# Adding each expert block's rows to the output by an accumulating indirect DMA instead of a final combine stage

## The chip, the cores and the metric

The kernel runs on one core of one Trainium2 chip. The metric is the device time of one execution in microseconds. Before the change the median of three runs is 2886.19 us (2883.3 to 2888.64).

## What is computed

The reference is a two-layer backbone over 1024 latent tokens of width 1024 (and 256 context tokens, which only layer 0 carries on). Each layer is a mixing stage followed by a mixture of experts with 16 experts, of which each token uses two:

```python
_, eidx = lax.top_k(jnp.where(emask, sel, -jnp.inf), TOP_K)
w = jnp.take_along_axis(aff, eidx, axis=1)
w = w / jnp.sum(w, axis=-1, keepdims=True)
...
def expert_block(args):
    xb, e = args
    return (jax.nn.silu(xb @ w_gate[e]) * (xb @ w_up[e])) @ w_down[e]
...
return jnp.zeros_like(h).at[tok_s].add(y[dest] * gate_s[:, None])
...
x_lat = x_lat + g2 * f_lat
```

The change touches the last layer (layer 1): there `x_lat + g2 * f_lat`, for the 1024 latent tokens, is the output. `g2` is one row of 1024 numbers, the same for all tokens; the weight `gate_s` is one number for each token and each of its two experts. All data are float32.

## The kernel before, in words

The kernel is a sequence of phases. A phase allocates its tiles and semaphores, runs a block with one instruction stream for each engine, then clears its semaphores and has all engines wait at a barrier (`Phase.__exit__`, lines 96 to 99). The phases of the last layer's mixture of experts are, in order:

**output_odd** (L2181) ends the mixing stage. For each of 8 tiles of 128 tokens it stores the residual stream to the DRAM tensor `x_d` (L2226) and the normed rows, which the experts read, to `h_d` (L2228).

**route** (L2417) picks the two experts of each token. SyncE's queue (SP) issues six loads of small constants, then, already here, the raw weights that the experts need first: gate and up of expert 0 (2 x 2 MB), down of expert 0 (2 MB), gate and up of expert 1 (2 x 2 MB). VectorE (DVE) works through a chain of some 70 small steps; each is followed by a wait on its own semaphore (`chain`, L73). The tokens of an expert are laid out in blocks of 128 slots, every expert padded to whole blocks, at most 32 blocks. Near the end of the chain DVE writes `in_block` (which block each token goes to, times the token's number, L2554 to L2560) and `in_lane` (which slot); TensorE multiplies the two, 16 products that are accumulated into `ps_slots` (128 x 33, L2587); DVE casts that to `slots`, the table of the token number in each slot of each block (L2567).

**experts** (L2612) runs over 16 experts and, for each, over its blocks. The program of an engine is a loop over pairs of experts with a loop over blocks inside; the counts are read from a table at run time. In one *turn*, for block n of expert e, the engines do this:

- TensorE (PE): the gate product into `ps_g` and the up product into `ps_u` (24 matmuls each, because each float32 operand is split into a high and a low part and three products are kept), the transposes of the rows of block n+1, then `lower(n-1)` (L2879): the down product of the block before, 24 matmuls into the two halves `ps_y[0]` and `ps_y[1]`; then, once `h` is there, the transposes of `h`, which the next turn's `lower` needs.
- ScalarE (ACT): Silu; at an expert's last block the high parts of the next expert's gate and up weights (`split_gu`, four pieces); the high part of the transposed rows; `lowered(n-1)` (L2742): `ps_y[0]` into the first half of the tile `y`; the high part of `h`; `store(n-1)` (L2748): it waits for both halves of `y` and issues a plain DMA of the 512 KB tile to block n-1 of the DRAM tensor `y_d`; at an expert's first block the high parts of its down weights (`split_d`, two pieces).
- DVE: the low parts of all of these, `h = silu * up` (L2835), and in `lowered(n-1)` (L2820) `ps_y[1]` into the second half of `y`.
- GpSimd (POOL): `fetch(n+1)` (L2689): it copies one column of `slots` to `at` (L2697) and issues an indirect DMA that gathers the 128 rows of the next block from `h_d` (L2701).
- SP: the next experts' raw weights, as their buffers come free (L2675).

There is one tile `y`. Both halves of `lowered(n)` wait until the store of block n-1 has landed (`y_out`); at the start a dummy store to `spare_d` (L2786) gives the first value. POOL waits for the last store before the phase ends (L2716).

**combine** (L2922) is the last phase. SP loads the gate row, spread over 128 partitions, and the 8 tiles of `x_d`. POOL issues 16 indirect gathers, for each tile of tokens the rows of its first and second expert from `y_d` (L2951). ACT weighs the first (L2958); DVE adds the weighted second (L2969), multiplies by the gate row (L2971) and adds to x (L2974), in halves of 512 columns; SP stores each half tile to the output (L2944).

Layer 0 uses the same route and experts, and its `y_d` is gathered by the stage that follows.

Of the kernel before, what the change touches and what calls it, by code (L numbers as in the profile page):

```python
# [24 lines left out]
F32 = mybir.dt.float32  # L25
# [27 lines left out]
WIN_ROWS = 8  # L53

# [2126 lines left out]
def output_odd(nc, k, w):  # L2181
# [4 lines left out]
    with Phase(nc, "ou1") as ph:  # L2186
# [18 lines left out]
        with nc.Block() as block:  # L2205

            @block.sync
            def _(sp):
# [177 lines left out]
def moe(nc, k, keep, l, t, nt):  # L2386
# [4 lines left out]
    k.slots = keep.enter_context(nc.sbuf_tensor(f"slots{l}", [P, max_blocks(nt) + 1], I32))  # L2391
    with Phase(nc, f"mw{l}") as ph:
# [24 lines left out]
def route(nc, k, l, nt, raw, lower, count, token, lane_row, block_row, ada_w, ada_b):  # L2417


    with Phase(nc, f"ro{l}") as ph:  # L2420
# [22 lines left out]
        in_block = ph.sb("in_block", [P, 2 * nt, most])  # L2443
# [7 lines left out]
        ps_slots = ph.ps("ps_slots", [P, most])  # L2451
# [6 lines left out]
        with nc.Block() as block:  # L2458
# [28 lines left out]
            def _(dve):  # L2487
# [66 lines left out]
                step(tt(in_block[:, :, :], bc(base[:, :, :].rearrange("p j t -> p (j t)"), 2, most), bc(block_no[:, :], 1, 2 * nt), ALU.is_equal))  # L2554
# [12 lines left out]
                step(nc.vector.tensor_copy(k.slots[:, :], ps_slots[:, :]))  # L2567
# [44 lines left out]
def experts(nc, k, l, raw, nt):  # L2612
# [5 lines left out]
    with Phase(nc, f"ex{l}") as ph:  # L2618
# [9 lines left out]
        y = ph.sb("y", [P, D])  # L2628
        ps_x = [ph.ps(f"ps_x{i}", [P, 4, P]) for i in range(2)]
# [41 lines left out]
        with nc.Block() as block:  # L2671

            @block.sync
            def _(sp):
                def one(e, p):  # L2675
# [12 lines left out]
            def _(pool):  # L2688
# [14 lines left out]

                nc.gpsimd.memset(y[:, 0:512], 0.0).then_inc(y_read[0], 1)
# [3 lines left out]
                fetch(0, True)  # L2708
                count = [None]

                def one(e, p, n):
                    count[0] = per_block(pool, e, lambda n, head, at_last: fetch(n + 1))

                for_experts(pool, one)
                pool.wait_ge(S["x_in"], 16 * count[0] + 16)
# [3 lines left out]
            def _(act):  # L2719
# [22 lines left out]
                def lowered(n):  # L2742

# [4 lines left out]
                def store(n):  # L2748
                    for i in range(2):
# [50 lines left out]
            def _(dve):  # L2800
# [19 lines left out]
                def lowered(n):  # L2820
                    dve.wait_ge(y_full[1], n + 1)
# [26 lines left out]
                nc.vector.memset(y[:, 512:], 0.0).then_inc(y_read[1], 1)  # L2848
                split_gu(0, 0, 0)
# [70 lines left out]


def combine(nc, k, l, nt):  # L2922


    with Phase(nc, f"co{l}") as ph:
        gate = ph.sb("gate", [P, D])
        x = [ph.sb(f"x{i}", [P, D]) for i in range(nt)]
        y = [[ph.sb(f"y{j}{i}", [P, D]) for i in range(nt)] for j in range(2)]
        gate_in = ph.sem("gate_in")
        x_in = [ph.sem(f"x_in{i}") for i in range(nt)]  # L2930
        y_in = [[ph.sem(f"y_in{j}{i}") for i in range(nt)] for j in range(2)]
        weighed, mixed, gated, done, out = (ph.sem(n) for n in ("weighed", "mixed", "gated", "done", "out"))
        with nc.Block() as block:  # L2933

            @block.sync
            def _(sp):
                sp.dma_start(gate[:, :], k.mod_d[l, 0, G2 * D:(G2 + 1) * D].partition_broadcast(P)).then_inc(gate_in, 16)
                for i in range(nt):
# [173 lines left out]
```

## Time and profile before

| | |
|---|---|
| median of three runs | 2886.19 us |
| the profiled execution | 2879.77 us, span 2878.0 us |
| PE busy | 2376.4 us, 83% of the span |
| DVE busy | 1561.4 us, 54% |
| ACT busy | 995.0 us, 35% |
| POOL busy | 577.9 us, 20% |
| DMA | 538.28 MB, mean 187 GB/s |
| blocks in the last layer | 23 (as many copies into `y`) |

The span runs from the first to the last instruction of the profiled execution. An engine is busy while an instruction of its own runs; waits, branches and the issue of DMAs are not counted. The number in brackets behind a timeline row is the idle time of the engine before it, with what ended that. Times of day (such as 2820.21) are microseconds from the start of the span. The names of the profile carry the phase in front: `ro_` is route, `ex_` experts, `co_` combine, `mw_` the raw weights. SPq, ACTq and POOLq are instructions of those engines' queues, among them the issue of a DMA.

### The profile page before, as it was taken

The numbers are of one execution on the slowest core, as the hardware profiler recorded it, in microseconds if no ns is written. First come the engines' busy times: TensorE is split into PE (matmuls) and PEld (weight loads), VectorE is DVE, ScalarE is ACT, GpSimd is POOL, SyncE is SP. The second block draws the span as 40 slices with busy tenths as digits, with TensorE's granted clock in tenths as the row PEclk, the third lists the DMA queues.
The fourth block names the chain that finished last, engine by engine and source line by source line (L and its number), as shares of the span: only waits on it lengthen the run. The fifth ranks groups of instructions, "written<-read, shape, count | busy, mean of one in ns | idle before, by whom it ended". The sixth has DMA issues, their size and how long they took to land. (4 is left out here: it accounts for less than half of the span.)

```text
span 2878.0 us, 31588 instructions
## 1 busy us (share of the span) xinstructions
PE 2376.4 (83%) x10611; PEld 1760.7 (61%) x10612; DVE 1561.4 (54%) x2095; ACT 995.0 (35%) x1313; POOL 577.9 (20%) x557
## 2 busy tenths in 40 slices
PE   5399969989895569999995878995997848999991
PEld 0278846656563158888884656763665737888770
DVE  2245554344433255665563878974773245577755
ACT  1122234333332044554452221123652114565541
POOL 0233314541111010000001434221413311000002
PEclk9999979999997679999997889997999969999995
DMA  9312144564332966766654763337853256687946
GB/s 385 122 45 63 37 169 151 169 178 113 92 81 89 416 224 234 281 257 244 233 204 155 248 234 96 107 95 188 214 136 104 105 183 249 230 318 268 351 163 252
DMA packets 311284, 538.28 MB, mean 187 GB/s; under 512 B 112398, under 2 KB 157188, under 8 KB 305029
## 3 DMA queue, kind: packets, MB, share of 16 engines
q1 hardware_dynamic: 182928, 396.60, 39.6%
q0 software_dynamic: 22000, 75.07, 7.6%
q10 hardware_dynamic: 106244, 65.20, 7.5%
q8 instruction: 62, 1.02, 0.1%
q14 instruction: 50, 0.40, 0.0%
HBM read 432.88 MB, written 118.60 MB: 192 GB/s over the span
## 5 line engine op out<-in xcount | busy, mean ns | idle before, releaser
L2801 DVE TENSOR_TENSOR ex_gu_lo<-mw_gu,ex_gu_hi 128x2048 fp32r<-128x2048 f32 x128 | 287.3, 2287 | 84.0 <-ACT ex_gu_hi L2721 84.0
L2721 ACT ACTIVATE ex_gu_hi<-mw_gu 128x2048 fp32r<-128x2048 f32 x128 | 237.6, 1911 | 134.7 <-DVE ex_y L2848 127.2
L1797 PE MATMUL at_ps_o<-at_pT,at_v_one 128*128 128x512 f32 x336 | 178.7, 613 | 9.4 <-ACT at_total L1572 9.2
L2875 PE MATMUL ex_ps_g<-ex_gu_hi,ex_xT_hi 128*128 128x512 f32 x408 | 168.6, 413 | 17.4 <-DVE ex_xT_lo L2801 10.2
L2697 POOL TENSOR_TENSOR ex_at<-slots,ex_nil 128x1 int32<-128x1 int32 x53 | 16.2, 305 | 800.1 <-PE ex_ps_x L2869 799.8
L2875 PE MATMUL ex_ps_y<-ex_d_hi,ex_hT_hi 128*128 128x512 f32 x408 | 166.5, 408 | 9.1 <-DVE ex_d_lo L2801 7.7
L2801 DVE TENSOR_TENSOR ex_d_lo<-mw_d,ex_d_hi 128x2048 fp32r<-128x2048 f32 x64 | 143.8, 2288 | 53.4 <-ACT ex_d_hi L2721 53.4
L1560 ACT ACTIVATE at_pT<-at_ps_s 128x512 f32<-128x512 f32 x168 | 99.4, 594 | 207.4 <-PE at_ps_s L1790 207.3
L2875 PE MATMUL ex_ps_g<-ex_gu_lo,ex_xT_hi 128*128 128x512 f32 x408 | 164.0, 402 | 0.0
L2875 PE MATMUL ex_ps_g<-ex_gu_hi,ex_xT_lo 128*128 128x512 f32 x408 | 163.7, 401 | 0.0
L2875 PE MATMUL ex_ps_y<-ex_d_hi,ex_hT_lo 128*128 128x512 f32 x408 | 162.4, 398 | 0.0
L2875 PE MATMUL ex_ps_y<-ex_d_lo,ex_hT_hi 128*128 128x512 f32 x408 | 162.2, 398 | 0.0
L2875 PE MATMUL ex_ps_u<-ex_gu_hi,ex_xT_lo 128*128 128x512 f32 x408 | 161.5, 396 | 0.0
L2875 PE MATMUL ex_ps_u<-ex_gu_hi,ex_xT_hi 128*128 128x512 f32 x408 | 161.4, 395 | 0.0
L2875 PE MATMUL ex_ps_u<-ex_gu_lo,ex_xT_hi 128*128 128x512 f32 x408 | 161.4, 395 | 0.0
L1137 DVE SCALAR_TENSOR_TENSOR po_acc<-cv_yT,cv_taps,po_acc 128x512 f32<-128x512 f32 (+1 forms) x120 | 146.3, 1282 | 0.0
L2721 ACT ACTIVATE ex_d_hi<-mw_d 128x2048 fp32r<-128x2048 f32 x64 | 119.1, 1909 | 31.3 <-DVE ex_y L2823 22.7
L1678 DVE TENSOR_REDUCE at_mx<-at_ps_t 128x1 f32<-128x512 f32 (+1 forms) x168 | 108.5, 677 | 25.9 <-PE at_ps_t L1769 25.1
L1769 PE MATMUL at_ps_t<-k_both,at_q_both 128*128 128x512 f32 (+1 forms) x208 | 103.1, 560 | 20.4 <-DVE at_mx L1678 10.4
L2177 PE MATMUL at_ps_o<-at_pT,at_vo 128*128 128x512 f32 (+3 forms) x256 | 114.1, 527 | 1.2 <-ACT at_pT L2000 0.8
L2721 ACT ACTIVATE ex_xT_hi<-ex_ps_x 128x512 fp32r<-128x512 f32 x106 | 57.5, 595 | 160.5 <-PE ex_ps_x L2869 160.5
L2835 DVE TENSOR_TENSOR ex_sg<-ex_sg,ex_ps_u 128x512 f32<-128x512 f32 x51 | 34.8, 683 | 134.9 <-PE ex_ps_u L2875 134.9
(497 smaller groups left out, 5722.2 us busy)
## 6 DMA issues: line engine op xcount, KB each, us to landing
mw_gu<-in_moe_w_gate SPq DMA_DIRECT2D x32, 2048.0 KB, 10.8
mw_gu<-in_moe_w_up SPq DMA_DIRECT2D x32, 2048.0 KB, 15.7
mw_d<-in_moe_w_down SPq DMA_DIRECT2D x32, 2048.0 KB, 7.5
y_d<-ex_y ACTq DMA_DIRECT2D x51, 512.0 KB
mod_mod_w<-in_ada_w SPq DMA_DIRECT2D x24, 1024.0 KB, 11.1
ro_mod_w<-in_ada_w SPq DMA_DIRECT2D x24, 1024.0 KB, 19.7
edge_d<-rows_d ACTq DMA_DIRECT2D x64, 160.0 KB, 2.7
cw_w_hi<-hT_d SPq DMA_DIRECT2D x20, 512.0 KB, 5.3
```

The costliest lines, as they stand in the source:

```text
L1137: ins = nc.vector.scalar_tensor_tensor(dst, src, o.taps[:, c, t:t + 1], dst, ALU.mult, ALU.add)
L1560: nc.scalar.activation(pT[u % 3][:, :], ps_s[u % 3][:, :], ACT.Exp).then_inc(S["exp_done"], 1)
L1678: nc.vector.tensor_reduce(mx[:, heads[0]:heads[-1] + 1, c], src.rearrange("p (h t) -> p h t", t=size), AX.X, ALU.max).then_inc(read, 1)
L1769: mm = nc.tensor.matmul(flat[:, n * size:(n + 1) * size], q_both[i % 2][g][:, j * P:(j + 1) * P], k.k0_both[:, g, a:a + size], start=True, ...
L1797: nc.tensor.matmul(ps_o[:, :], v_one[:, kt, g:g + 2, :].rearrange("p a d -> p (a d)"), pT[u % 3][:, :], start=(u == plan.first[i, g]), sto ...
L2177: nc.tensor.matmul(ps_o[g][:, c0 * P:c1 * P], vo[h % 2][:, kt, :, :].rearrange("p a d -> p (a d)"), pT[s % 3][:, 0:n], start=(s == plan.fi ...
L2697: nc.gpsimd.tensor_tensor(at[:, :], slots[:, bass.ds(within(n, most), 1)], nil[:, :], ALU.add).then_inc(S["at_ready"], 1)
L2721: nc.scalar.activation(dst, src, ACT.Copy).then_inc(sem, 1)
L2801: sub = lambda dst, a, b, sem: nc.vector.tensor_tensor(dst, a, as_f32(b), ALU.subtract).then_inc(sem, 1)
L2835: nc.vector.tensor_tensor(h[:, :], sg[:, :], ps_u[:, :], ALU.mult).then_inc(S["h_ready"], 1)
L2875: mm = nc.tensor.matmul(out, a[:, c, :], b[:, c, cols], start=(c == 0 and j == 0), stop=(c == chunks - 1 and j == 2))
```

## The change

In the last layer no rows go to `y_d`, and `combine` is gone. `output_odd` stores the residual stream to the output itself. The route stage makes two more tables: `rows`, the row of the output for each slot (for empty slots 8192, beyond the last row), with one column of 8192 ahead, and `shares`, the weight of each slot. In the experts, DVE alone takes both halves of `ps_y` to `y`, and multiplies by the slot's share and by the gate row on the way. POOL, in each turn behind the gather of block n+1, waits until `y` holds block n-2, copies that block's column of `rows`, and issues an indirect DMA that adds the 128 rows of `y` to the output; rows out of bounds are skipped. The first of these, with the column of 8192 alone, stands for the dummy store. Then POOL copies the share column for DVE's next turn. After the loop POOL issues the last two. The gate row is loaded by SP's first DMA of the experts, and DVE waits for it before its first weight piece.

```diff
+NO_ROW = 1 << 13
...
@@ output_odd
-                    sp.dma_start(k.x_d[i * P:(i + 1) * P, :], x[i % 2][:, :]).then_inc(x_out[i % 2], 16)
+                    sp.dma_start(k.out[0, i * P:(i + 1) * P, :], x[i % 2][:, :]).then_inc(x_out[i % 2], 16)
...
@@ route
+        tables = 1 + l
+        in_block = ph.sb("in_block", [P, 2 * nt, tables * most])
...
+        ps_slots = ph.ps("ps_slots", [P, tables * most])
...
                 step(nc.vector.tensor_copy(tok_f[:, :], tok[:, 0:nt]))
+                if l == 1:
+                    step(ts(tok_f[:, :], tok_f[:, :], -float(NO_ROW), None, ALU.add))
                 for j in range(2):
-                    b = in_block[:, j * nt:(j + 1) * nt, :]
+                    b = in_block[:, j * nt:(j + 1) * nt, 0:most]
+                    if l == 1:
+                        step(tt(in_block[:, j * nt:(j + 1) * nt, most:], b, bc(k.weight[:, j, 0:nt], 2, most), ALU.mult))
...
                 dve.wait_ge(slots_full, 1)
-                step(nc.vector.tensor_copy(k.slots[:, :], ps_slots[:, :]))
+                if l == 1:
+                    step(ts(k.rows[:, 1:], ps_slots[:, 0:most], float(NO_ROW), None, ALU.add))
+                    step(ts(k.slots[:, :], k.rows[:, 1:], NO_ROW - 1, None, ALU.bitwise_and))
+                    step(nc.vector.tensor_copy(k.shares[:, :], ps_slots[:, most:]))
+                    step(nc.vector.memset(k.rows[:, 0:1], NO_ROW))
+                else:
+                    step(nc.vector.tensor_copy(k.slots[:, :], ps_slots[:, :]))
...
@@ experts, SP
+                if last:
+                    sp.dma_start(gate2[:, :], k.mod_d[l, 0, G2 * D:(G2 + 1) * D].partition_broadcast(P)).then_inc(gate_in, 16)
...
@@ experts, POOL
+                def take_share(n):
+
+                    nc.gpsimd.tensor_tensor(share[:, :], k.shares[:, bass.ds(within(n, most), 1)], zero[:, :], ALU.add).then_inc(share_ready, 1)
+
+                def add_rows(column, turns):
+
+                    for i in range(2):
+                        pool.wait_ge(y_read[i], turns)
+                    nc.gpsimd.tensor_tensor(row[:, :], k.rows[:, bass.ds(within(column, most), 1)], nil[:, :], ALU.add).then_inc(row_ready, 1)
+                    pool.wait_ge(row_ready, 1)
+                    pool.sem_clear(row_ready)
+                    pool.indirect_dma_start(k.out[0, :, :], bass.IndirectOffsetOnAxis(row[:, 0:1], 0), y[:, :], None,
+                                            bounds_check=nt * P - 1, oob_is_err=False, compute_op=ALU.add).then_inc(S["y_out"], 16)
...
+                def turn(n, head, at_last):
+                    fetch(n + 1)
+                    if last and not isinstance(n, int):
+                        add_rows(n - 1, n)
+                        take_share(n - 1)
...
+                if last:
+                    add_rows(count[0] - 1, count[0])
+                    take_share(count[0] - 1)
+                    add_rows(count[0], count[0] + 1)
...
@@ experts, ACT: lowered(n) and store(n)
+                    if last:
+                        return
...
-                for i in range(2):
-                    act.wait_ge(y_read[i], 1)
-                act.dma_start(k.spare_d, y[0:1, :]).then_inc(S["y_out"], 16)
+                if not last:
+                    for i in range(2):
+                        act.wait_ge(y_read[i], 1)
+                    act.dma_start(k.spare_d, y[0:1, :]).then_inc(S["y_out"], 16)
...
@@ experts, DVE
                 def lowered(n):
+                    if last:
+                        dve.wait_ge(share_ready, n + 1)
+                        for i in range(2):
+                            c = slice(i * 512, i * 512 + 512)
+                            dve.wait_ge(y_full[i], n + 1)
+                            if not i:
+                                dve.wait_ge(S["y_out"], 16 * n + 16)
+                            nc.vector.scalar_tensor_tensor(y[:, c], ps_y[i][:, :], share[:, 0:1], gate2[:, c], ALU.mult, ALU.mult).then_inc(y_read[i], 1)
+                        return
...
                 nc.vector.memset(y[:, 512:], 0.0).then_inc(y_read[1], 1)
+                if last:
+                    dve.wait_ge(gate_in, 16)
...
-def combine(nc, k, l, nt):
...
-            combine(nc, k, 1, LT)
```

## Rows read from the trace of the kernel before

**Rows 1.** The page: busy time of PE, and the chain that ended last, by engine.

```profile
PE 2376.4 (83%) x10611; PEld 1760.7 (61%) x10612; DVE 1561.4 (54%) x2095; ACT 995.0 (35%) x1313; POOL 577.9 (20%) x557
...
DVE 1%; DMA 1%; issue 0%; POOL 0%; DVEq 0%; PEldq 0%
```

**Rows 2.** Timeline from the last block's copy into `y` to the first instruction of `combine`.

```profile
2820.21 0.69 DVE L2823 COPY ex_y<-ex_ps_y 128x512 f32<-128x512 f32 x1 [8.72 <-PE ex_ps_y L2875]
2821.11 0.35 ACTq L2751 DMA_DIRECT2D y_d<-ex_y  x1
2827.21 0.34 SPq L2937 DMA_DIRECT2D co_gate<-mod_d  x1
```

**Rows 3.** Windows: PE, PEld, DVE, ACT, POOL busy us (instructions), clock, DMA share, GB/s.

```profile
2520.00:2540.00 20.00, 20.00 (x94) 16.30 (x93) 17.82 (x14) 15.48 (x14) 2.11 (x3) 1.00 0.54 198
2540.00:2560.00 20.00, 20.00 (x94) 16.27 (x93) 13.19 (x11) 9.57 (x10) 2.10 (x3) 1.00 1.02 390
...
2680.00:2700.00 20.00, 17.23 (x80) 13.61 (x79) 13.17 (x11) 12.45 (x10) 1.15 (x2) 1.00 1.02 378
2700.00:2720.00 20.00, 17.65 (x81) 13.90 (x80) 15.79 (x12) 12.87 (x12) 2.93 (x2) 1.00 0.87 322
```

**Rows 4.** Timeline of turns in mid-stage: DVE's copies into `y`, a weight piece, POOL's gather.

```profile
2509.02 0.68 DVE L2823 COPY ex_y<-ex_ps_y 128x512 f32<-128x512 f32 x1
...
2527.13 0.68 DVE L2823 COPY ex_y<-ex_ps_y 128x512 f32<-128x512 f32 x1
...
2534.84 4.49 DVE L2801 TENSOR_TENSOR ex_gu_lo<-mw_gu,ex_gu_hi 128x2048 fp32r<-128x2048 f32 x2
...
2502.34 0.28 POOL L2697 TENSOR_TENSOR ex_at<-slots,ex_nil 128x1 int32<-128x1 int32 x1 [16.17 <-PE ex_ps_x L2869]
2503.40 0.96 POOL L2701 DMA_INDIRECT ex_x<-h_d,ex_at  x1 [0.78 <-POOL ex_at L2697]
...
2538.57 0.81 POOL L2697 TENSOR_TENSOR ex_at<-slots,ex_nil 128x1 int32<-128x1 int32 x1 [15.99 <-PE ex_ps_x L2869]
```

**Rows 5.** Waits in the expert loop, 2385 to 2810: total us, times, longest.

```profile
DVE ex_d_lo L2801 <- ACT ex_d_hi L2721: 27.4, 15, 2.0
ACT ex_d_hi L2721 <- DVE ex_y L2823: 17.8, 7, 4.7
ACT ex_gu_hi L2721 <- DMA mw_gu<-in_moe_w_up: 7.6, 2, 5.1
```

**Rows 6.** Groups of instructions, 2280 to 2880: the scalar-tensor-tensor form on DVE.

```profile
L2969 DVE SCALAR_TENSOR_TENSOR co_y<-co_y,weight 128x512 f32<-128x512 f32 x16 | 11.9, 746 | 20.0 <-DMA co_y<-y_d,dest 20.0
```

**Rows 7.** DMA, 2400 to 2800: the stores' queue (share of 16 engines); landing of `co_y` gathers.

```profile
q10 hardware_dynamic: 3024, 11.01, 6.8%
...
DMA to landing us min/median/max: 8.7/17.3/20.9
```

**Rows 8.** Timeline of route's products and of the DVE steps around them.

```profile
2349.13 0.80 PE L2580 MATMUL ro_ps_before<-ro_upto,ro_ones 128*128 128x128 f32 x2 [1.49 <-POOL ro_upto L2604]
2349.72 0.45 PE L2581 MATMUL ro_ps_total<-ro_upto,ro_ones 128*128 128x16 f32 x2
...
2358.00 0.17 DVE L2555 CAST ro_tok_f<-ro_tok 128x8 f32<-128x8 int32 x1
2358.21 0.43 DVE L2560 TENSOR_TENSOR ro_in_block<-ro_in_block,ro_tok_f 128x264 f32<-128x264 f32 x1
2358.79 7.01 PE L2587 MATMUL ro_ps_slots<-ro_in_block,ro_in_lane 128*128 128x33 f32 x32 [8.62 <-DVE ro_in_block L2560]
```

**Rows 9.** Start of the experts: timeline, and the landing of `combine`'s gate load.

```profile
2367.27 0.48 DVE L2848 MEMSET ex_y<- 128x512 f32 x1 [1.17 <-PEq L99]
2370.10 8.90 DVE L2801 TENSOR_TENSOR ex_gu_lo<-mw_gu,ex_gu_hi 128x2048 fp32r<-128x2048 f32 x4 [2.34 <-ACT ex_gu_hi L2721]
2380.34 0.77 PE L2875 MATMUL ex_ps_g<-ex_gu_hi,ex_xT_hi 128*128 128x512 f32 x1 [5.13 <-DVE ex_xT_lo L2801]
...
co_gate<-mod_d SPq DMA_DIRECT2D x1, 512.0 KB, 4.3
```

More of the change, by code:

```diff
@@ L2442, in route @@
         base = ph.sb("base", [P, 2, nt])
-        in_block = ph.sb("in_block", [P, 2 * nt, most])
+        tables = 1 + l
+        in_block = ph.sb("in_block", [P, 2 * nt, tables * most])
         in_lane = ph.sb("in_lane", [P, 2 * nt, P])
@@ L2628, in experts @@
         y = ph.sb("y", [P, D])
+        last = l == 1
+        if last:
+            gate2, share, zero, row = ph.sb("gate2", [P, D]), ph.sb("share", [P, 1]), ph.sb("zero", [P, 1]), ph.sb("row", [P, 1], I32)
+            gate_in, share_ready, row_ready = ph.sem("gate_in"), ph.sem("share_ready"), ph.sem("row_ready")
         ps_x = [ph.ps(f"ps_x{i}", [P, 4, P]) for i in range(2)]
@@ L2748, in store @@
                 def store(n):
+                    if last:
+                        return
                     for i in range(2):
@@ L2848, in _ @@
                 nc.vector.memset(y[:, 512:], 0.0).then_inc(y_read[1], 1)
+                if last:
+                    dve.wait_ge(gate_in, 16)
                 split_gu(0, 0, 0)
@@ L2919, in _ @@
                 lower(total[0] - 1, NE - 1)
-def combine(nc, k, l, nt):
[L2925 to L2938, printed above, removed]
-                    sp.dma_start(x[i][:, :], k.x_d[i * P:(i + 1) * P, :]).then_inc(x_in[i], 16)
-                for i in range(nt):
-                    for half in range(2):
-                        c = slice(half * 512, (half + 1) * 512)
-                        sp.wait_ge(done, 2 * i + half + 1)
-                        sp.dma_start(k.out[0, i * P:(i + 1) * P, c], x[i][:, c]).then_inc(out, 16)
-                sp.wait_ge(out, 16 * 2 * nt)
-            @block.gpsimd
-            def _(pool):
-                for i in range(nt):
-                    for j in range(2):
-                        pool.indirect_dma_start(y[j][i][:, :], None, k.y_d,
-                                                bass.IndirectOffsetOnAxis(k.dest[:, j, i:i + 1], 0)).then_inc(y_in[j][i], 16)
-            @block.scalar
-            def _(act):
-                for i in range(nt):
-                    act.wait_ge(y_in[0][i], 16)
-                    nc.scalar.activation(y[0][i][:, :], y[0][i][:, :], ACT.Copy, scale=k.weight[:, 0, i:i + 1]).then_inc(weighed, 1)
-            @block.vector
-            def _(dve):
-                dve.wait_ge(gate_in, 16)
-                for i in range(nt):
-                    for half in range(2):
-                        n, c = 2 * i + half + 1, slice(half * 512, (half + 1) * 512)
-                        a, b = y[0][i][:, c], y[1][i][:, c]
-                        dve.wait_ge(weighed, i + 1)
-                        dve.wait_ge(y_in[1][i], 16)
-                        nc.vector.scalar_tensor_tensor(b, b, k.weight[:, 1, i:i + 1], a, ALU.mult, ALU.add).then_inc(mixed, 1)
-                        dve.wait_ge(mixed, n)
-                        nc.vector.tensor_tensor(b, b, gate[:, c], ALU.mult).then_inc(gated, 1)
-                        dve.wait_ge(gated, n)
-                        dve.wait_ge(x_in[i], 16)
-                        nc.vector.tensor_tensor(x[i][:, c], x[i][:, c], b, ALU.add).then_inc(done, 1)
```

13 lines of the change are left out of this document (10 added, 3 removed).

## The prediction

> **What bounds the kernel now.** I read the page first, then the end of the span, then the expert loop, then its start. The page gives PE 2376.4 us of the span, and a chain that ended last of one per cent DVE and one per cent DMA [rows 1]: that chain has no PE in it, so the end of the kernel is a stretch in which PE has nothing to do. The timeline shows it: the last block's copy into `y` ends at 2820.90, the store follows at 2821.11, the first instruction of `combine` comes at 2827.21 [rows 2], and the span ends at 2878.0. From the last copy to the end are 57.1 us, all of it on the path. The expert loop is another thing: there PE is busy for all 20.00 us of the windows, at clock 1.00, while DVE goes up to 17.82 [rows 3]. A turn takes 18.1 us, from one copy into `y` to the next (2509.02 to 2527.13) [rows 4]. PE falls short only at 2680 to 2720, by 2.77 and 2.35 us, where DMA is near 1 and ACT waits 7.6 us in all for weights [rows 3, 5]. So a microsecond taken off the end or put on the start counts in full; in the loop it counts only where PE is made to wait.
>
> **The end: what is removed.** The 57.1 us from the last copy to the end go, and the tail of the last add takes their place. The nearest thing to this tail is the store's: from the end of the copy to the first instruction of `combine` 6.3 us [rows 2], which hold the store's issue, its landing and the exits of the same two phases that the changed kernel still has to leave. To this come three extras. POOL stands where ACT stood: a copy of a column, a semaphore, then the issue, 1.06 us from the start of the one to the start of the other [rows 4], which is 1.1 us more than ACT's direct issue. Then POOL's issue itself is 0.96 us where ACT's was 0.35 [rows 2, 4], so 0.6. And the add has to read its destination. What an adding DMA costs the trace does not show: a store takes 6.8% of 400 us in 21 stores, that is 1.3 us of all 16 engines each [rows 7]. The add lies between nothing more (one stream, and empty slots skipped, which could even save a little) and 2.6 us more (the destination read and written as two further passes); I take 1.3, since queues are empty there and one more stream is read. A far upper bound is a row of `combine`: its gathers land 8.7 us after the issue at the least and 17.3 at the median [rows 7], but 16 of them stand behind each other. Sum: 6.3 + 1.1 + 0.6 + 1.3 = 9.3 us, and 57.1 - 9.3 = **47.8 us saved**.
>
> **The start: what is added.** Route is a serial chain, so its new steps count in full. Before the first product DVE has one more small step, 0.21 us (2358.00 to 2358.21), and one product of 128x264, 0.43 and a gap of 0.03 [rows 8]. Behind the products it has four steps in place of one, 3 x 0.21 = 0.6. The products become 66 columns wide: 32 records in 7.01 us are 0.219 us each with 33 columns, and two records with 128 columns take 0.59 (2349.13 to 2349.72), 0.295 each [rows 8]; 66 columns lie between, so 0 to 2.4 us, by a straight line 0.8. That is 2.1 us. In the experts DVE now waits for the gate row ahead of its first piece. SP issues that load as its first instruction there, at about 2367.2, where DVE's first stands (2367.27); the same load took 4.3 us to land in `combine` [rows 9], so 2371.5. DVE began its pieces at 2370.10, and PE's first product at 2380.34 waited for that DVE chain [rows 9]. So 1.4 us later; between a gain of 1.0 (ACT no longer waits for the memset of `y` ahead of its first piece) and a loss of 4, if the row has to wait behind the 10 MB of weights on the same queue. Together **3.5 us lost**.
>
> **The loop.** DVE gets two scalar-tensor-tensor instructions for one copy: 2 x 0.75 [rows 6] - 0.68 [rows 4] = 0.8 us a turn. What hides it: ACT no longer has to wait for DVE's copy before it goes on to the down weights (it issued the store), a wait of 17.8 us in 7 turns, and DVE waited 27.4 us in 15 turns for just those pieces [rows 5]; in the crowded turns DVE loses 0.8 and gets back up to 2.0. Without that cover it would cost 0.8 us in each of 22 turns. I take nothing. POOL's queue gets three small instructions and one DMA; behind them stands only the gather of the block after next, which isn't due until PE has done the next block's transposes, and POOL idles 16 us a turn [rows 4]. The moved write costs engine time: 1.3 us more for each add, as above. Where the queues are full and PE already waits, that is paid; I count the two turns of 2680 to 2720 [rows 3], **2.6 us lost**. The ends: -1 (empty slots skipped) and +21 (2.6 us in eight crowded turns).
>
> What an add has in hand: it may be issued 1.3 us after the second half of `y` is written, and must have landed when DVE, one turn later, wants to write `y` again; both writes take 1.5. So a landing of up to 18.1 - 1.3 - 1.5 = 15.3 us costs nothing in the steady state.
>
> **Sum.** -47.8 + 3.5 + 2.6 = -41.7 us. The profiled execution took 2879.8 us and would take 2838; it lies 6.4 below the median of the runs shown, so on that median 2886.2 - 41.7 = 2844.5 us.
>
> **Rivals.**
> *The adds don't land within a turn (slower).* Place: DVE's wait for `y_out` ahead of the first half of `y`; behind it in DVE's queue stand the low parts of `h`, of the down weights and of the next gate weights, and PE waits for these. A turn becomes landing + 2.8 us. The saving is used up at 41.7 / 22 = 1.9 us a turn, a landing of 17.2. At the gathers' longest, 20.9 [rows 7], a turn is 23.7: 22 x 5.6 = 123 lost, 2968 us. For it: row-wise DMAs in `combine` did take 17.3 at the median. Against: those were stacked, and in the loop one add is under way at a time. 0.06. A landing between 15.3 and 17.2 gives 2845 to 2886: 0.05 faster and 0.02 unchanged. POOL's part of the turn can grow: its 0.81 us copy at 2538.57 ended at 2539.38, just behind a DVE piece that ended at 2539.33, half of 4.49 us [rows 4]. If the copy ahead of an add is held like that for a whole piece, 2.2 us, the landing that costs nothing is 13.1 and the one that uses up the saving 15.0; 0.02 of the 0.06 stand for that. By the Trainium skill (SBUF — State Buffer, Who interferes with whom) a DVE instruction with two inputs in SBUF keeps out a GpSimd instruction that reads SBUF until it is done, and this row agrees.
>
> *The DMA engines become the bound.* Seven of the 22 windows of 20 us from 2380 to 2820 have a DMA share of 0.86 or more; [rows 3] show three of them. With 2.6 us more for an add in eight turns 21 us are lost in place of 2.6: 2863 us. Against: the one at 2540, with a share of 1.02, still held PE at 20.00. 0.12. By the Trainium skill (Collectives: The Full Stack, Part 3) an add in the DMA engines runs at half the rate of a copy since it reads two sources; with that an add would take 2.6 us where the store took 1.3, and the sum would be the one above.
>
> *DVE becomes the bound.* At 17.82 of 20 us [rows 3] 0.8 more a turn leave little. If nothing is given back: 22 x 0.8 = 18, 2862 us. 0.06.
>
> **Chances.** Forecast 0.69; the DMA engines 0.12; DVE 0.06; a landing a little too long 0.05 faster and 0.02 unchanged; slower 0.06. Faster by over 0.2% (5.8 us, about what a measurement here can tell): 0.92; within it 0.02; slower 0.06. The range 2830 to 2866 takes in the ends of the tail (-2 and +6), of the start (-3 and +5) and both middle rivals' times; left out are the long landings, the stall and the far end of the crowded turns, some 0.2.
>
> **What would show it.** Right: no `combine`; some 9 us from DVE's last write of `y` to the end of the span; PE's first expert product 3 to 4 us later after the start of route; turns of 18.1 us in mid-loop; no DVE wait for a DMA in them. Wrong: DVE idle ahead of its write of `y` until an add lands; PE short of 20.00 in windows that were full; or a last add that takes over 15 us.

## The result, and the profile after

The changed kernel takes 2847.82 us (median of four runs, 2847.1 to 2849.44) beside 2884.74 (2879.12 to 2888.64) for the kernel before on the same chip: a ratio of 0.9874 with an interval of 0.9857 to 0.9892, or 36.9 us less. The profiled execution took 2847.74 us, with a span of 2844.5.

The page of the changed kernel, its busy times and the chain that ended last:

```profile
PE 2388.0 (84%) x10611; PEld 1766.6 (62%) x10612; DVE 1547.1 (54%) x2076; ACT 973.1 (34%) x1282; POOL 635.2 (22%) x613
...
PE 13%; DVE 1%; DMA 1%; issue 1%; ACT 0%; ACTq 0%; POOL 0%; DVEq 0%; SPq 0%; POOLq 0%
```

The chain has PE in it now, 13%, where it had none [rows 1]: the expert loop reaches almost to the end. The timeline of the end, without PE's rows:

```profile
2827.70 0.75 DVE L2885 SCALAR_TENSOR_TENSOR ex_y<-ex_ps_y,ex_share,ex_gate 128x512 f32<-128x512 f32 x1 [5.93 <-PE ex_ps_y L2943]
...
2830.53 0.75 DVE L2885 SCALAR_TENSOR_TENSOR ex_y<-ex_ps_y,ex_share,ex_gate 128x512 f32<-128x512 f32 x1 [2.08 <-PE ex_ps_y L2943]
2831.52 0.19 POOL L2736 TENSOR_TENSOR ex_row<-rows,ex_nil 128x1 int32<-128x1 int32 x1 [11.91 <-DVE ex_y L2885]
2832.90 1.55 POOL L2739 DMA_INDIRECT out<-ex_y,ex_row  x1 [1.19 <-issue]
```

The last write of `y` ends at 2830.53 + 0.75 = 2831.28, and the span at 2844.5: a tail of 13.22 us where the same stretch was 57.1 [rows 2]. Cut in three from the first step of route (`ro_sel`), the two profiles compare so:

| stretch | before | changed | difference |
|---|---|---|---|
| start of route to PE's first expert product | 41.77 | 43.74 | +1.97 |
| that product to the last write of `y` | 440.56 | 442.32 | +1.76 |
| last write of `y` to the end of the span | 57.10 | 13.22 | -43.88 |

That is -40.15 us. The spans differ by only 33.5, since route began at 2338.57 in the one execution and at 2345.22 in the other. Of these 6.65 us, 3.98 are there already when `output_odd` issues its first residual store (at 2202.34 and 2206.32), ahead of everything that the change touched. From that store to the start of route it is 136.2 us before, and 136.8 to 139.8 in the changed kernel and the eleven below, all of which store to the output; whether the new destination has a part in that is not shown. So stretches are compared from route on, and the medians beside them.

Windows of the expert loop (PE, PEld, DVE, ACT, POOL busy us, clock, DMA share, GB/s):

```profile
2520.00:2540.00 20.00, 20.00 (x93) 16.20 (x93) 14.58 (x13) 12.84 (x10) 3.77 (x7) 1.00 0.80 262
2540.00:2560.00 20.00, 20.00 (x93) 16.20 (x93) 18.98 (x14) 13.51 (x12) 7.11 (x6) 1.00 0.85 280
2680.00:2700.00 20.00, 18.66 (x87) 14.80 (x85) 11.88 (x8) 10.36 (x9) 5.06 (x5) 1.00 1.04 382
2700.00:2720.00 20.00, 17.35 (x69) 13.88 (x70) 19.15 (x16) 13.32 (x11) 7.69 (x5) 0.83 0.78 273
```

PE is full in mid-loop and short at 2680 to 2720, as in [rows 3]. What is new there is the clock of the last row, 0.83: for 6.8 of these 20 us TensorE was granted 1.2 GHz in place of 2.4, from the end of a wait of 2.87 us for `h` on. DVE goes up to 18.98 us without holding PE back. The waits of the loop, 2385 to 2815, those on DMAs and down weights (total us, times, longest):

```profile
DVE ex_d_lo L2858 <- ACT ex_d_hi L2773: 9.6, 7, 3.0
ACT ex_gu_hi L2773 <- DMA mw_gu<-in_moe_w_up: 7.1, 1, 7.1
...
ACT ex_d_hi L2773 <- DMA mw_d<-in_moe_w_down: 1.7, 1, 1.7
```

No wait of DVE for an add is among them. DVE's wait for the high down weights fell from 27.4 us to 9.6, and ACT's wait for `y`, 17.8 us, is gone [rows 5]. The adds' landing (2385 to 2850) and their queue (2400 to 2800; packets, MB, share of 16 engines):

```profile
L2739 POOL DMA_INDIRECT out<-ex_y,ex_row x24: 1549/1586/5119, 2407.4 to 2832.9; - x24
...
DMA to landing us min/median/max: 3.9/8.6/14.4
```
```profile
q0 software_dynamic: 6192, 19.09, 18.4%
```

An add lands after 8.6 us at the median, at the longest 14.4. Queue q0 holds gathers and adds; before, it held 21 gathers alone:

```profile
q0 software_dynamic: 3024, 11.01, 7.5%
```

These are 7.5% of 400 us, so 1.43 us of all engines each. Less 22 of these, the 21 adds are 10.5%, **2.0 us each**, where a store was 1.3 [rows 7]. The bytes of the used rows alone moved: (19.09 - 11.53) / 21 = 0.36 MB.

The start (timeline; some rows between are left out):

```profile
2364.86 0.17 DVE L2564 TENSOR_SCALAR ro_tok_f<-ro_tok_f 128x8 f32<-128x8 f32 x1
2365.07 0.43 DVE L2568 TENSOR_TENSOR ro_in_block<-ro_in_block,weight 128x264 f32<-128x264 f32 x1
...
2366.12 7.07 PE L2604 MATMUL ro_ps_slots<-ro_in_block,ro_in_lane 128*128 128x66 f32 x32 [9.30 <-DVE ro_in_block L2571]
...
2375.05 0.34 SPq L2697 DMA_DIRECT2D ex_gate<-mod_d  x1
...
2378.71 8.90 DVE L2858 TENSOR_TENSOR ex_gu_lo<-mw_gu,ex_gu_hi 128x2048 fp32r<-128x2048 f32 x4 [3.00 <-DMA ex_gate<-mod_d]
...
2388.96 0.76 PE L2943 MATMUL ex_ps_g<-ex_gu_hi,ex_xT_hi 128*128 128x512 f32 x1 [5.78 <-DVE ex_xT_lo L2858]
```

With 66 columns the products take 7.07 us, with 33 they took 7.01 [rows 8]. DVE waits 3.00 us for the gate row, which lands 3.6 us after its issue.

### The profile page after: what moved, and what is told of

Same layout as the page of the kernel before. It is cut to its first block and busy times, and to the rows that moved or that the text cites. A ratio compares the mean times of both kernels' runs of the same rounds, so it can differ in the third digit from the quotient of the medians.

```text
span 2844.5 us, 31555 instructions
## 1 busy us (share of the span) xinstructions
PE 2388.0 (84%) x10611; PEld 1766.6 (62%) x10612; DVE 1547.1 (54%) x2076; ACT 973.1 (34%) x1282; POOL 635.2 (22%) x613
```

## The experiments

Eleven kernels, each measured beside the kernel before on its own chip. "Over 18.12" is what the turns after the first take beyond 18.12 us, from the transposes of `h` of one to those of the next; it lies in two or three turns between 2670 and 2740, in two_adds in six, in add_first in all but two. The next two columns are the second and third stretch of the table above. These three columns come from one profile of each kernel; kernels whose loops are alike (changed and act_last; halves and best; before and no_combine) agree within 0.6 us in the first two.

| kernel | median us | ratio to before (95%) | over 18.12 | loop | tail |
|---|---|---|---|---|---|
| before | | | 6.0 | 440.6 | 57.10 |
| changed | 2847.82 | 0.9874 (0.9857 to 0.9892) | 7.0 | 442.3 | 13.22 |
| no_combine | 2833.94 | 0.9822 (0.9803 to 0.9842) | 5.5 | 440.8 | 6.32 |
| plain_write | 2835.47 | 0.9838 (0.9817 to 0.9860) | 1.3 | 436.5 | 10.35 |
| empty_adds | 2834.17 | 0.9835 (0.9811 to 0.9859) | 1.0 | 436.0 | 9.87 |
| two_adds | 2857.51 | 0.9906 (0.9887 to 0.9926) | 20.7 | 455.4 | 14.98 |
| act_waits | 2845.64 | 0.9865 (0.9847 to 0.9883) | 7.3 | 441.5 | 13.49 |
| plain_held | 2836.84 | 0.9821 (0.9798 to 0.9845) | 5.9 | 439.7 | 10.33 |
| full_store | 2838.29 | 0.9835 (0.9817 to 0.9854) | 3.8 | 438.9 | 9.86 |
| add_first | 2964.59 | 1.0277 (1.0260 to 1.0295) | 127 | 562.3 | 13.25 |
| act_last | 2836.03 | 0.9829 (0.9811 to 0.9847) | 7.3 | 442.9 | 4.56 |
| halves | 2841.57 | 0.9845 (0.9825 to 0.9865) | 6.8 | 440.9 | 10.98 |
| best | 2834.42 | 0.9824 (0.9801 to 0.9846) | 6.8 | 441.1 | 8.80 |

### The removal alone, and the adding alone

**no_combine**: the kernel before without its last phase; the residual stream goes straight to the output.

```diff
-                    sp.dma_start(k.x_d[i * P:(i + 1) * P, :], x[i % 2][:, :]).then_inc(x_out[i % 2], 16)
+                    sp.dma_start(k.out[0, i * P:(i + 1) * P, :], x[i % 2][:, :]).then_inc(x_out[i % 2], 16)
...
-            combine(nc, k, 1, LT)
```

> The kernel before with the combine stage left out and the residual stream stored straight to the output; the experts' rows still go to y_d and are not added, so that part of the computation is missing. It prices the removal alone. Theory (the whole stretch after the last copy into y was on the path, and only the store's landing and the exits stay): some 6 us from the last copy into y to the end in place of 57.1, so about 51 us less than before, ratio 0.982. Rival (part of the end is fixed and would stay in any kernel): less than 45 us off. What the changed kernel lies above this one, some 12 us by the first theory, is what its adds, its start and its loop cost.

Its median lies 48.1 us under that of before, its tail is 6.32 us: the store and its exit, as in [rows 2]. **plain_write**: the changed kernel, but the rows overwrite those of the output.

```diff
-                                            bounds_check=nt * P - 1, oob_is_err=False, compute_op=ALU.add).then_inc(S["y_out"], 16)
+                                            bounds_check=nt * P - 1, oob_is_err=False).then_inc(S["y_out"], 16)
```

> The changed kernel with the add taken out of its DMAs: the same rows are written over the output rows, not added, so the sum is missing. It prices the adding. Theory A (the tail of 13.2 us in place of the 9.3 forecast is the reading of the destination): the tail falls to 10 or 11 us, the engine time of a DMA from 2.1 to 1.0 to 1.3 us, the median landing in the loop from 8.6 to about 6. Theory B (it is the row-wise issue by POOL and its completion): the tail stays at 12.5 or more and the landing within 1 us. Both: the whole within 5 us of the changed kernel.

**empty_adds**: the adds use the column that names no row.

```diff
-                    nc.gpsimd.tensor_tensor(row[:, :], k.rows[:, bass.ds(within(column, most), 1)], nil[:, :], ALU.add).then_inc(row_ready, 1)
+                    nc.gpsimd.tensor_tensor(row[:, :], k.rows[:, 0:1], nil[:, :], ALU.add).then_inc(row_ready, 1)
```

> The changed kernel with the column of out-of-bounds rows for every add: the DMAs are issued and waited for but move no rows, so the experts' part is missing from the output. Theory (the adds are covered in the loop): from the first expert product to the last write of y 442 us as in the changed kernel, within 2 us; the tail falls from 13.2 to 8 or 9 us (issue 1.6, a landing near the 3.9 us of the dummy add, the exits). Rival (the adds' traffic costs the loop): the stretch falls by 4 us or more, and the 7.1 us wait for weights near 2690 shrinks.

The queue of gathers and writes, 2400 to 2800 (packets, MB, share), and the landings, 2385 to 2850, first of the plain write, then of the empty adds:

```profile
q0 software_dynamic: 6336, 19.61, 13.1%
```
```profile
DMA to landing us min/median/max: 2.5/6.7/12.1
```
```profile
q0 software_dynamic: 6336, 11.56, 8.9%
```
```profile
DMA to landing us min/median/max: 2.7/5.9/11.5
```

Without the gathers' 7.9% a plain write takes 5.2% of 400 us in 21, 1.0 us, and an add 2.0 for the same bytes. The Trainium skill (Collectives: The Full Stack, Part 3) finds the adding step of a ring ReduceScatter at about half the rate of an AllGather's copies, because the add reads two sources; the ratio of these two shares agrees. In the tail adding is worth 13.22 - 10.35 = 2.9 us, and moving the rows at all 0.5: theory A of plain_write is right there, and the tail of empty_adds is longer than the 8 or 9 us expected.

The loop is what both theories of plain_write missed, with the whole more than 5 us off, and what the rival of empty_adds had: 5.8 us less than in the changed kernel for the plain write, 6.3 for the empty adds, both about 4.5 less than in no_combine. So adding costs the loop some 5.7 us (7.0 - 1.3 over 18.12), yet the changed kernel stands only 1 above before there. Something in the change gives 4 to 5 us back.

**two_adds**: the same add twice, the second to the scratch tensor `x_d`; `y` waits for both.

```diff
+                    pool.indirect_dma_start(k.x_d, bass.IndirectOffsetOnAxis(row[:, 0:1], 0), y[:, :], None,
+                                            bounds_check=nt * P - 1, oob_is_err=False, compute_op=ALU.add).then_inc(S["y_out"], 16)
```

> The changed kernel with a second add of the same rows, into a scratch tensor, behind each add; the next write of y waits for both. It doubles the suspected cost. Theory (a landing of up to 15.3 us costs nothing; beyond it a turn is the landing plus 2.8 us): both land some 6 to 8 us later than one, 15 to 17 us at the median after the first issue, so single turns stretch by 0 to 4 us where weights are loading; the loop grows by 5 to 30 us, the tail by 4 to 7, in all 9 to 37 us over the changed kernel. Rival (the landing has ample room and only the end feels it): the loop within 2 us, the tail plus 4 to 7 us.

Its waits on DMAs, 2385 to 2815:

```profile
DVE ex_y L2887 <- DMA x_d<-ex_y,ex_row: 22.4, 7, 6.1
...
ACT ex_d_hi L2775 <- DMA mw_d<-in_moe_w_down: 20.9, 6, 7.1
...
ACT ex_gu_hi L2775 <- DMA mw_gu<-in_moe_w_up: 12.7, 1, 12.7
```

The loop takes 13.1 us more, within what was expected. DVE waits for an add seven times and ACT for down weights six times; six turns are longer than 18.12 us, the others stay there. The tail grew by 1.8 us where 4 to 7 were expected: so the second add must run mostly beside the first.

### What gives the 4 to 5 us back

The prediction had named ACT, which need no longer wait for DVE's write of `y` ahead of the down weights. **act_waits** puts that wait back; **plain_held** puts it into plain_write.

```diff
                 def store(n):
                     if last:
+                        act.wait_ge(y_read[1], n + 2)
                         return
```

> The changed kernel with one wait put back: in each turn ACT waits for DVE's write of the second half of y before it goes on to the down weights, as it had to before the change in order to issue the store. Nothing of the computation is left out. Theory (part of what the adding costs in the crowded turns is paid by ACT no longer being held there): the waits of DVE's low down weights for ACT's high ones go back from 9.6 us in 7 turns to 20 us or more, the time from PE's first expert product to the last write of y grows from 442.3 to 445 to 449 us, the median by 2 to 6 us over the changed kernel's. Rival (ACT's earlier start is worth nothing, and the kernels without an add were quicker in the loop for another reason, such as DVE writing both halves of y): the waits for the down weights may come back, but the loop stays within 1 us of 442.3.

> The kernel of the plain write (each block's rows overwrite the output's rows and are not added) with ACT held as before the change: it waits for DVE's write of y before its down weights. Between that kernel (turns in the crowded stretch 1.3 us over 18.12 in all) and the kernel before without combine (5.5 us over) two things differ: ACT was held there, and a block's store moved all 128 rows, where the indirect write moves only the used ones. Theory H (ACT's hold makes the 4.2 us): turns of the crowded stretch 4 to 6 us over, 439.5 to 441 us from PE's first expert product to the last write of y. Theory S (the store's bytes make them): 1 to 2 us over, 436 to 437.5 us.

**full_store** has POOL store all of `y` to scratch in place of the add.

```diff
-                    pool.indirect_dma_start(k.out[0, :, :], bass.IndirectOffsetOnAxis(row[:, 0:1], 0), y[:, :], None,
-                                            bounds_check=nt * P - 1, oob_is_err=False, compute_op=ALU.add).then_inc(S["y_out"], 16)
+                    pool.dma_start(k.y_d[0:P, :], y[:, :]).then_inc(S["y_out"], 16)
```

> The changed kernel with a plain store of the whole tile y, 512 KB, to a scratch tensor in place of the add, issued by POOL at the same place; nothing is added to the output. ACT is not held. Theory S (bytes in the crowded stretch: a turn there moves 6 MB of weights, which are 15.7 us at 400 GB/s, and 0.5 MB of gather, and the store decides whether that fits into 18.12): turns of the crowded stretch 4 to 6 us over 18.12 in all, 440 to 441 us from PE's first expert product to the last write of y. Theory H (ACT's hold made the difference): 1 to 2 us over, 436 to 437.5 us.

In act_waits the waits came back:

```profile
DVE ex_d_lo L2860 <- ACT ex_d_hi L2773: 20.0, 14, 3.1
...
ACT ex_d_hi L2773 <- DVE ex_y L2887: 17.7, 7, 5.3
...
ACT ex_gu_hi L2773 <- DMA mw_gu<-in_moe_w_up: 6.1, 1, 6.1
```

and the time did not: 7.3 us over 18.12 beside 7.0, the loop 0.9 us shorter, the median 2.2 lower. The rival is right there. With a plain write, though, the same hold takes the excess from 1.3 us to 5.9, as theory H had it; and without the hold a store of the full 512 KB takes it to 3.8, between the two theories. So any one of a hold of ACT, a full store and an add takes the crowded stretch from 1.3 us past 18.12 to between 3.8 and 7.0, and the hold on top of the add costs nothing more (a full store on top of the add was not run). The change took two of them away, and put in the third.

What is lost there is of two kinds, which the windows tell apart: time in which PE waits, and time in which it runs at 1.2 GHz. The same windows as above, in order of plain_write, plain_held and full_store:

```profile
2680.00:2700.00 20.00, 19.45 (x90) 15.66 (x89) 15.99 (x11) 14.97 (x12) 7.36 (x5) 1.00 1.04 398
2700.00:2720.00 20.00, 19.81 (x91) 15.86 (x91) 18.81 (x16) 13.70 (x11) 7.62 (x5) 1.00 0.88 321
```
```profile
2680.00:2700.00 20.00, 18.12 (x84) 14.29 (x82) 14.03 (x12) 13.07 (x11) 4.39 (x5) 1.00 1.03 389
2700.00:2720.00 20.00, 19.11 (x75) 15.43 (x76) 18.40 (x13) 12.76 (x10) 4.51 (x5) 0.83 0.83 306
```
```profile
2680.00:2700.00 20.00, 18.18 (x77) 14.31 (x76) 14.51 (x10) 13.39 (x11) 4.10 (x4) 0.91 1.02 385
2700.00:2720.00 20.00, 20.00 (x93) 16.29 (x93) 19.25 (x16) 12.73 (x10) 6.34 (x7) 1.00 0.90 337
```

PE's waiting is 40 us less its busy time. A clock of 0.83 over 20 us is 6.8 us at 1.2 GHz, one of 0.91 about 3.5.

| kernel | over 18.12 | PE waiting | the rest | at 1.2 GHz |
|---|---|---|---|---|
| before [rows 3] | 6.0 | 5.1 | 0.9 | none |
| changed | 7.0 | 4.0 | 3.0 | 6.8 |
| plain_write | 1.3 | 0.7 | 0.6 | none |
| plain_held | 5.9 | 2.8 | 3.1 | 6.8 |
| full_store | 3.8 | 1.8 | 2.0 | 3.5 |

So of the 5.7 us that adding costs in the loop, and of the 4.6 of the hold, about 2.5 each stand with the clock. By waiting alone an add costs 3.3 us over plain_write, the hold 2.0 and the full store 1.1, and the hold and the store of the kernel before together 4.4. That is what the change gives back there; the add takes most of it, and the time at 1.2 GHz comes on top.

What tips the clock these runs do not show. Two waits of PE where it falls in plain_held:

```profile
2698.65 0.66 PE L2978 MATMUL ex_ps_h<-ident,ex_sg 128*128 128x128 f32 x4 [1.19 <-DVE ex_sg L2903]
2700.89 0.79 PE L2945 MATMUL ex_ps_g<-ex_gu_hi,ex_xT_hi 128*128 128x512 f32 x1 [1.58 <-issue]
```

The kernel before has the same two, as far apart, and kept 2.4 GHz:

```profile
2690.00 0.65 PE L2908 MATMUL ex_ps_h<-ident,ex_sg 128*128 128x128 f32 x4 [1.19 <-DVE ex_sg L2835]
2692.23 0.50 PE L2875 MATMUL ex_ps_g<-ex_gu_hi,ex_xT_hi 128*128 128x512 f32 x1 [1.58 <-issue]
```

Late weights stand ahead of these waits. ACT's longest single wait for `up` is 3.0 us in plain_write, 4.5 in full_store, 4.8 in plain_held, 5.1 before and 7.1 in the changed kernel; the totals do not tell the kernels apart (5.3 in plain_write, 4.8 in plain_held). How a turn's lateness is handed on to the next load, and why the hold on top of the add costs nothing, is not settled by these runs.

### The place in POOL's queue

**add_first**: add and share ahead of the gather.

```diff
                 def turn(n, head, at_last):
-                    fetch(n + 1)
                     if last and not isinstance(n, int):
                         add_rows(n - 1, n)
                         take_share(n - 1)
+                    fetch(n + 1)
```

> The changed kernel with the two steps of POOL's turn exchanged: the add of a finished block and the copy of the share ahead of the next gather, not behind it. Nothing of the computation is left out. Theory (the place behind the gather is what keeps the add's wait off the path): in one turn of the changed kernel y is written by 2520.20, the add is issued at 2521.52 and the share taken by 2523.34; a gather behind that is issued at about 2524.6 and lands 6.3 us later at 2531, where PE wants the rows at 2528.94. So PE waits 2 us in each of some 21 turns, 6 where the landing is the longest of 9.8: the loop takes 442 + 40 to 130 us, and the saving of the change is used up. Rival (the gather has slack enough, the order is free): the loop stays within 5 us of 442, and no wait of PE for a DMA of x is seen.

In order: POOL's timeline in one turn of it, DVE's in the same turn, and PE's wait for the gathers, 2385 to 2815:

```profile
2520.77 1.59 POOL L2739 DMA_INDIRECT out<-ex_y,ex_row  x1 [0.90 <-POOL ex_row L2736]
2521.83 2.06 POOL L2730 TENSOR_TENSOR ex_share<-shares,ex_zero 128x1 f32<-128x1 f32 x1
2523.86 2.24 POOL L2721 TENSOR_TENSOR ex_at<-slots,ex_nil 128x1 int32<-128x1 int32 x1
2526.90 0.99 POOL L2725 DMA_INDIRECT ex_x<-h_d,ex_at  x1 [0.81 <-POOL ex_at L2721]
```
```profile
2521.56 4.50 DVE L2858 TENSOR_TENSOR ex_d_lo<-mw_d,ex_d_hi 128x2048 fp32r<-128x2048 f32 x2 [1.11 <-ACT ex_d_hi L2773]
```
```profile
PE ex_ps_x L2937 <- DMA ex_x<-h_d,ex_at: 73.9, 16, 6.7
```

All turns but two take 21 to 27 us, the loop 120 us more, and the kernel is 2.8% slower than before the change. The order decides the sign. PE's waits for the gathers are 73.9 of the 120 us. Much of the rest stands with the clock, at 0.91 in the mean where the changed kernel has 0.99; the loop from 2420 to 2800, first of add_first, then of the changed kernel:

```profile
2420.00:2800.00 380.00, 312.71 (x1314) 251.45 (x1313) 210.75 (x159) 157.40 (x129) 81.44 (x79) 0.91 0.64 213
```
```profile
2420.00:2800.00 380.00, 376.01 (x1733) 304.46 (x1732) 268.94 (x210) 198.69 (x167) 90.72 (x103) 0.99 0.80 273
```

Two of POOL's copies of one column take 2.06 and 2.24 us: they end at 2523.89 and 2526.10, with the two halves of DVE's piece (2521.56 + 2.25 = 2523.81, and 2526.06). The Trainium skill (SBUF — State Buffer, Who interferes with whom) has a DVE instruction with two inputs in SBUF keep out a GpSimd instruction that reads SBUF; these rows agree. In the changed kernel the share's copy is held the same way, and there nobody waits for it.

### The two ends

**act_last**: ACT writes the last block to scratch.

```diff
-                    add_rows(count[0], count[0] + 1)
...
+                if last:
+                    for i in range(2):
+                        act.wait_ge(y_read[i], total[0] + 1)
+                    act.dma_start(k.x_d[0:P, :], y[:, :]).then_inc(last_out, 16)
+                    act.wait_ge(last_out, 16)
```

> The changed kernel, but ACT writes the last block's rows, by a plain DMA, to a scratch tensor: the last block is not added to the output. Theory (the exit after the last landing is longer by 2 us where POOL issued the last DMA): tail 6.3 us as in the kernel before without combine, within 0.7. Rival (the exit is longer because of the changed phases themselves, their semaphores and barriers, whoever issues the last DMA): tail 8.3 us or more.

**halves** (its core): the row numbers `end_row` are worked out before the waits, and the gate row is loaded in route between the first expert's up and down weights.

```diff
-                    add_rows(count[0], count[0] + 1)
+                    for i in range(2):
+                        pool.wait_ge(y_read[i], count[0] + 1)
+                        nc.gpsimd.tensor_tensor(spare[:, i:i + 1], nil[:, :], nil[:, :], ALU.add)
+                        pool.indirect_dma_start(k.out.rearrange("o t (a c) -> (o t a) c", a=2), bass.IndirectOffsetOnAxis(end_row[i][:, 0:1], 0),
+                                                y[:, i * 512:i * 512 + 512], None,
+                                                bounds_check=2 * nt * P - 1, oob_is_err=False, compute_op=ALU.add).then_inc(S["y_out"], 16)
```

> The changed kernel with three edits at its two ends, nothing of the computation left out: the gate row is loaded in the route stage, so that DVE needn't wait for it; the last block's row numbers are worked out ahead of the last write of y; and the last add is issued in two halves of 512 columns, the first as soon as the first half of y is written. Theory (the start pays 0.65 us for the gate row; the tail is a serial chain of the copy of the row numbers with its gap, 1.6 us, an issue of 1.55 us, a landing that grows with the bytes, and an exit of 5.5 us): start 0.6 to 1.0 us shorter, tail 13.2 - 1.2 - 1 to 2 = 10 to 11 us; in all some 3 us, less than the timing can tell, so the profile decides. Rival (what POOL issues last costs by the issue, not by the bytes, and two issues stand one behind the other): tail 13 us or more.

**best**: halves, with DVE at the last wait.

```diff
-                pool.wait_ge(S["y_out"], 16 * count[0] + (32 if last else 16))
...
+                if last:
+                    dve.wait_ge(S["y_out"], 16 * total[0] + 32)
+                    nc.vector.scalar_tensor_tensor(y[:, 0:1], gate2[:, 0:1], share[:, 0:1], gate2[:, 0:1], ALU.mult, ALU.mult)
```

> The kernel with the two ends shortened (gate row loaded in route, row numbers worked out early, last add in two halves) with one more edit: the last wait for the adds is DVE's, not POOL's, and POOL leaves its program once it has issued them. Nothing of the computation is left out. Theory (what is long after the last landing is POOL coming out of a wait: 2.4 us from the end of the data to the end of the span where ACT waited, 4.0 where POOL waited for ACT's store, 6.0 where POOL waited for its own DMA): tail 10.98 - 1.6 to 3.6 = 7.4 to 9.4 us. Rival (the exit is as long after any indirect DMA, whoever waits): tail within 0.5 of 10.98.

The DMA engines' busy tenths in the last 8.0 us of the span, in slices of 0.2 us, of one kernel after the other: changed, no_combine, act_last, halves, best.

```profile
DMA  9134637633000000000000000000000000000000
```
```profile
DMA  0000000000000499999900000000000000000000
```
```profile
DMA  0000000000000000000002999998000000000100
```
```profile
DMA  6574245411000000000000000000000000000000
```
```profile
DMA  5226545100919211565430000000000000000000
```

Zeros at the right are the exit. It is 6.0 us in the changed kernel and in halves, where POOL waits for a DMA that it issued (5.2 to 6.4 in the seven other kernels where it does); 4.0 in no_combine, where POOL waits for ACT's store; 2.4 in act_last, where ACT waits for its own (one slice of an instruction load apart); and 3.8 in best, where DVE waits for POOL's adds. Between halves and best nothing but the waiting engine differs: 2.2 us of exit, and 10.98 to 8.80 in the tail, within what was expected. In act_last the tail is even 1.8 us under no_combine's, where the theory had the two alike within 0.7: its direction was right and its size too small. What POOL does in that time the trace does not show.

The first expert product comes 42.06 us after the start of route in halves, 1.68 earlier than in the changed kernel and more than the 0.6 to 1.0 expected: that is what the wait for the gate row cost. Best beats both kernels: its ratio to before ends at 0.9846, where that of the changed kernel begins at 0.9857. By medians it is 13.4 us under the changed kernel, of which its three stretches explain 1.7 + 1.2 + 4.4 = 7.3; the rest lies ahead of route or in scatter.

## Why the prediction came out, point by point

The time is 3.3 us above the forecast and inside its range. By medians the change is worth 36.9 us and by the profile's stretches 40.15, where the sum had 41.7. The main mechanism is as predicted: the whole end after the last copy was on the path, and no_combine shows it. The sum is closer than its terms by luck: a tail that was too cheap stands against a start and a loop that were too dear.

- **The tail was too short by 3.9 us** (9.3 predicted, 13.22 measured), the one step that missed by more than 2 us. Beside the store's 6.32 in no_combine the extras were put at 1.1 + 0.6 + 1.3 = 3.0, and are 6.9. POOL's chain ahead of the issue: 2832.90 - 2831.28 = 1.62 where ACT had 0.21 [rows 2], so 1.4 for 1.1. The issue: 0.6 by plain_write (2.7 us from issue to end of data, the store 2.1), as predicted, but 1.55 us long for an add. The adding: 2.9 for 1.3. Its upper end, 2.6 for two further passes, was the nearer value. And the exit, taken as that of the store, is 2.0 longer; that was in no term.
- **The start** was 3.5 predicted, 1.97 measured. Steps ahead of the products +0.68 (0.67 predicted) and behind them +0.56 (0.6) are as read from [rows 8]. The wider products cost 0.06 us for 0.8: the straight line between a 33 and a 128 column product was the wrong choice within 0 to 2.4, since the time of 32 products did not follow their columns here. The gate row: +0.67 for 1.4, which the halves run takes apart into 1.68 of waiting and 1.0 gained (41.77 + 1.30 for the steps of route would be 43.07, and it stands at 42.06), because ACT no longer waits for the memset; the prediction had that gain as its lower end of 1.0 and the wait in its value.
- **The loop** was +2.6 predicted, +1.76 measured, and its reasons were only half right. The adds did fit into a turn: 14.4 us at the longest under the bound of 15.3, no wait of DVE for one. But the crowded turns, which were to bring the whole 2.6, brought 1.0 (7.0 over 18.12 against 6.0). Another 1.1 lies ahead of the transposes of `h` of the second turn (37.7 us from the first expert product, 36.6 before), where TensorE's clock rose later; the 15 us from the first expert product on, before and changed:

```profile
2380.34:2395.34 15.00, 13.85 (x57) 11.06 (x57) 5.17 (x4) 5.71 (x6) 0.26 (x1) 0.89 0.88 314
```
```profile
2388.96:2403.96 15.00, 14.75 (x56) 11.68 (x56) 4.26 (x2) 4.79 (x5) 0.00 (x0) 0.82 0.89 314
```

  The nine kernels that wait there for the gate row take 37.4 to 38.0 us for this part, the four that do not (before, no_combine, halves, best) 36.6 to 37.0, so part of the row's price seems to lie behind the start. The last turn gives 0.4 back. No term of the sum had that, nor the 6.8 us at 1.2 GHz in the crowded turns. An add takes 2.0 us of all engines, not 2.6, and costs there are not a sum: an add is worth 5.7 us in a kernel without the hold of ACT and the full store, and 1.0 over before. What the prediction named as cover for DVE's extra 0.8 us a turn, ACT's missing wait, is not needed: act_waits has the hold and the longer DVE work, and all its turns but the first and two of the crowded ones stay at 18.1. DVE had slack enough of its own, and the 18 us of the rival "DVE becomes the bound" did not come.
- **The rivals.** The long landing did not come, though two_adds shows its mechanism, 22.4 us of waits on `y`, at about twice the DMA. The DMA engines as the bound show in one stretch only; 21 us, the price of eight crowded turns, come near to what two_adds lost (20.7 over 18.12), not the change. The order in POOL's queue, which the prediction took as given and found free of cost, is what the sign hangs on: 117 us lie between add_first and the changed kernel.

## What to carry to other kernels

A final pass that only gathers, weighs and adds can go into the loop as an adding DMA if that lands within a turn; ask first what stands behind it in the issuing queue, since the same DMA ahead of the gather made the kernel slower than before. Cost the tail as its own serial chain (row numbers, issue, landing, exit), with the full price of the add; then shorten it, for there every microsecond counts in full. In a stretch where transfers just fit into a turn do not add up single costs: each alone can spend the slack, and read TensorE's waiting and its clock apart, since here 4.0 us of waiting came with 3.0 us of slower running.

## What the hardware showed that was not expected

- An exit is 2.2 us shorter when DVE in place of POOL waits for the last adds, with the same DMAs (3.8 against 6.0 us).
- Around the same two waits of PE, 1.19 and 1.58 us, TensorE's clock fell to 1.2 GHz in plain_held and stayed at 2.4 in the kernel before.
- POOL's issue of an adding indirect DMA takes 1.55 us at the least, of a plain one 0.98; some adds' take 2.9 and one 5.12, at 2709.74, and the longest of a plain one 4.55.
- An indirect add whose rows all lie out of bounds still lands only after 2.7 us at the least, and takes 1.0% of 400 us in 21, 0.2 us of all engines each.
- A product of 128x66 takes as long as one of 128x33, 7.07 and 7.01 us for 32, at 1.2 GHz both.
